# The low part of each weight chunk in two GpSimd instructions of 512 columns

## The diff under test

GpSimd's subtraction for a chunk is written as two instructions on columns 0 to 511 and 512 to 1023. The second one signals `lo_ready`; the counts that TensorE waits for stay as they were.

```diff
             def four(i):
                 for s in range(RING):
                     pool.wait_ge(hi_ready, i * RING + s + 1)
-                    nc.gpsimd.tensor_tensor(w_lo[:, s, :], w_raw[:, s, :], w_hi[:, s, :].bitcast(F32),
-                                            ALU.subtract).then_inc(lo_ready, 1)
+                    for half in (slice(0, CW // 2), slice(CW // 2, CW)):
+                        ins = nc.gpsimd.tensor_tensor(w_lo[:, s, half], w_raw[:, s, half], w_hi[:, s, half].bitcast(F32),
+                                                      ALU.subtract)
+                    ins.then_inc(lo_ready, 1)
             rounds(pool, N_CHUNKS // RING, four)
```

## What the kernel has to compute

```python
def _swiglu(xn, w_gate, w_up, w_down):
    return (jax.nn.silu(xn @ w_gate) * (xn @ w_up)) @ w_down
...
        x = x + _rms(m, g[1])
        f = _swiglu(_rms(x, g[2]), ffn_w_gate[i], ffn_w_up[i], ffn_w_down[i])
        x = x + _rms(f, g[3])
```

## The kernel as it stood

| | |
|---|---|
| time, median of 3 runs | 2971.45 us (2968.43 to 2975.7) |
| profiled execution: time, span | 2970.09 us, 2968.2 us |
| TensorE matmul busy (PE) | 2844.1 us, 96% |
| VectorE busy (DVE) | 1490.6 us, 50% |
| ScalarE busy (ACT) | 931.0 us, 31% |
| GpSimd busy (POOL) | 1128.6 us, 38%, 461 instructions |
| mean granted clock of TensorE | 0.971 |
| TensorE busy in 1400 to 1700 us | 300.00 of 300 us |
| TensorE busy in 1700 to 2000 us | 283.05 of 300 us |

### Its profile

How to read it: one execution, slowest core, us unless ns; L and a number is a source line. 1 busy time by engine, 2 the same in 40 slices (tenths; PEclk the granted TensorE clock), 3 DMA queues, 4 the chain that set the end, 5 groups by cost and what they waited for, 6 DMA issues and landing times.

```text
span 2968.2 us, 36120 instructions
## 1 busy us (share of the span) xinstructions
PE 2844.1 (96%) x13540; PEld 2363.5 (80%) x13540; DVE 1490.6 (50%) x2015; ACT 931.0 (31%) x1291; POOL 1128.6 (38%) x461
## 2 busy tenths in 40 slices
PE   6999999999999999998999999989999989999997
PEld 5888877888787888876888878977888878788886
DVE  4544547875765544037443057647443066564412
ACT  3333424663313222234222233323222231332222
POOL 1343224102342544432444433223444434344443
PEclk9999989999999999999999999989999999999998
DMA  7564223001232333331333322212333322233332
GB/s 260 171 191 144 65 81 118 29 22 57 78 94 63 113 99 94 104 112 57 99 99 99 100 84 77 65 52 84 93 98 99 102 79 97 78 100 94 96 99 92
DMA packets 106121, 284.95 MB, mean 96 GB/s; under 512 B 38669, under 2 KB 38797, under 8 KB 104675
## 3 DMA queue, kind: packets, MB, share of 16 engines
q1 hardware_dynamic: 99360, 257.64, 28.7%
q10 hardware_dynamic: 6643, 25.64, 2.4%
HBM read 280.98 MB, written 8.85 MB: 98 GB/s over the span
## 4 chain that ended last, share of the span: by engine, by line
issue 62%; POOL 24%; PE 12%; POOLq 1%; DVE 0%; DMA 0%; ACT 0%; ACTq 0%; DVEq 0%
POOL w_lo L576 24%; PE ps L422 4%; PE ps L424 4%; PE ps L423 4%; DMA hot<-in_onehot 0%; POOLq L575 0%; POOLq L165 0%; PE ps L590 0%; DVE x L2105 0%; DVE tmp L2099 0%; PE ps L467 0%; ACT w_hi L415 0%; PE ps L462 0%; PE ps L459 0%; ACTq L1216 0%
## 5 line engine op out<-in xcount | busy, mean ns | idle before, releaser
L576 POOL TENSOR_TENSOR w_lo<-w_raw,w_hi 128x1024 fp32r<-128x1024 f32 x452 | 1127.7, 2499 | 1826.2 <-ACT w_hi L415 1826.1
L422 PE MATMUL ps<-u_hi,w_hi 128*128 128x512 f32 x2240 | 891.3, 398 | 53.6 <-DVE u_lo L1909 35.0
L423 PE MATMUL ps<-u_lo,w_hi 128*128 128x512 f32 x2240 | 882.1, 394 | 0.0
L424 PE MATMUL ps<-u_hi,w_lo 128*128 128x512 f32 x2240 | 881.8, 394 | 0.0
L415 ACT ACTIVATE w_hi<-w_raw 128x1024 fp32r<-128x1024 f32 x452 | 474.7, 1054 | 817.9 <-PE ps L424 788.3
L422 PEld LDWEIGHTS ps<-u_hi,w_hi 128*128 128x128 f32 x2240 | 427.2, 191 | 150.8 <-DVE u_lo L1909 37.6
L423 PEld LDWEIGHTS ps<-u_lo,w_hi 128*128 128x128 f32 x2240 | 427.2, 191 | 89.6 <-issue 1.9
L424 PEld LDWEIGHTS ps<-u_hi,w_lo 128*128 128x128 f32 x2240 | 426.2, 190 | 90.0
L424 PE MATMUL ps<-h_hi,w_lo 128*128 128x512 f32 x704 | 278.4, 395 | 0.0
L422 PE MATMUL ps<-h_hi,w_hi 128*128 128x512 f32 x704 | 278.4, 395 | 0.0
L423 PE MATMUL ps<-h_lo,w_hi 128*128 128x512 f32 x704 | 278.3, 395 | 0.0
(11 more groups left out here) (288 smaller groups left out, 3358.6 us busy)
## 6 DMA issues: line engine op xcount, KB each, us to landing
w_raw<-in_stream SPq DMA_DIRECT2D x452, 512.0 KB, 3.6
late_ring<-in_ada_late ACTq DMA_DIRECT2D x32, 512.0 KB, 5.2
ada_ring<-in_ada SPq DMA_DIRECT2D x8, 1024.0 KB, 7.8
dilated_bias_rows<-dilated_bias SPq DMA_DIRECT2D x18, 244.1 KB, 5.7
band_a<-dilated_bias_rows SPq DMA_DIRECT2D x96, 28.0 KB, 2.0
x<-in_x SPq DMA_DIRECT2D x8, 256.0 KB, 5.7
bias_rows<-bias_scratch ACTq DMA_DIRECT2D x4, 512.0 KB, 7.6
out_yT<-x SPq DMA_DIRECT2D x8, 256.0 KB, 2.0
```

The costliest lines, as they stand in the source:

```text
L422: nc.tensor.matmul(o, w[0], v[0], start=start, stop=False)
L423: nc.tensor.matmul(o, w[0], v[1], start=False, stop=False)
L424: return nc.tensor.matmul(o, w[1], v[0], start=False, stop=stop)
L576: nc.gpsimd.tensor_tensor(w_lo[:, s, :], w_raw[:, s, :], w_hi[:, s, :].bitcast(F32), ALU.subtract).then_inc(lo_ready, 1)
```

## Expected

The prediction took TensorE to set the end where the change acts. From 2971.4 us it added 0.6 us for two w_lo waits and took off 2 us at stage boundaries, giving 2970 us, range 2962 to 2978.

## On the chip

The edit hardly moved the run time (-0.46%).

With the low parts in halves the kernel takes 2957.46 us (median of 6 runs, 2956.1 to 2962.14) against 2969.89 us of the kernel before, run beside it (6 runs, 2968.43 to 2975.7). The ratio is 0.9954 with a 95% interval of 0.9942 to 0.9965: about 12.4 us faster. The forecast of 2970 us and its range from 2962 us missed this.

A forecast was written before the change was run, and what follows sets the result against it.

The forecast's parts named there:

- TensorE bounds the kernel and GpSimd has slack: Steady state: a chunk lasts TensorE about 5.44 us, GpSimd's low part 2.40 to 2.62 us, with 1826 us idle on GpSimd.
- The forecast of 0.3 us for the second instruction: On GpSimd: if each second half cost 0.3 us more, 136 us of added busy time, all inside its idle time.
- The number of waits: TensorE's waits for w_lo: two places, 9.3 us before, each to grow by 0.3 us, so 0.6 us on the path.
- Casts are held until GpSimd ends and come free sooner: VectorE's 88 casts: each caught one ends about 1.3 us sooner, perhaps 90 us in all, but TensorE does not wait.
- TensorE waits for VectorE only at stage boundaries: VectorE is on the path only in 7 waits for u_lo at stage boundaries, 35.0 us in all.
- mostly dry there: At stage boundaries GpSimd has mostly run out of work, with the ring of four low-part slots full.
- the 2 us: Gain at stage boundaries: one caught instruction of 1.3 us in one or two of the seven u_lo waits, so -2 us.
- a gain of at most one catch at each boundary: Stage boundaries, the fast side: collisions released at every boundary would give 2960 us.

## Review

### Why the prediction was wrong

**The cause of the gain.** In the kernel before, a VectorE instruction that multiplies softmax probabilities in the latent attention was caught behind GpSimd's 2.37 us instruction in each head pair, took up to 1.85 us instead of 0.49 (eight of 64 did), and TensorE waited for it: 8.6 us in 9 waits. With halves it is held by the first half only, 1.27 us long, and takes 0.73 us; the waits fell to 1.8 us, and a head pair took 20.06 us instead of 21.03. Over the stage that is 138.78 to 130.81 us, 8.0 us of the 12.4 us. With only eight of the 452 chunks in halves the kernel already reached a ratio of 0.9973 (0.9962 to 0.9983), where the full change has 0.9954. With an instruction of 1016 columns and one of 8 for these chunks it gained nothing (1.0001), and with GpSimd's work for them left out but for 8 columns it gained the same 0.9973. So the main cause is shown: the hold of one multiply in each head pair, by the length of the instruction that holds it. In the traces of the two runs that relieved only these multiplies, two stretches behind the stage were about 3 us shorter together as well, with less time at TensorE's lower clock; this is seen in both traces and not tested by itself.

**TensorE bounds the kernel and GpSimd has slack: right.** The change added 114 us to GpSimd's busy time, and TensorE's waits for the low part grew only from 9.3 to 11.6 us. The forecast of 0.3 us for the second instruction is near the mean of 0.25 us that a chunk grew by, but the instruction by itself costs 0.14 us (2.54 against 2.40 us where VectorE was idle), and the rest is GpSimd being held in its turn. The number of waits was mis-sized: 8 instead of 2, 2.3 us instead of 0.6 us.

**Casts are held until GpSimd ends and come free sooner: right.** 90 us were forecast for the 88 casts, 88.6 us were measured (196.0 to 107.4). The close fit is partly luck: the 1.3 us that each caught cast was to gain would have made up to 114 us, and the mean gain was 1.0 us. What was not seen: 54.9 us came back in the subtraction right behind them, now caught by the second half. Neither mattered, as TensorE waits for none of the two.

**"TensorE waits for VectorE only at stage boundaries": this step failed.** The argument went from the most expensive held instruction (the feed-forward cast, off the path) to the longest wait in the list (u_lo, 35.0 us) and gave that wait 2 us. It became 0.6 us longer (35.6 us). The forecast took GpSimd to be mostly dry there, but it made one more low part at each of them, and before the change that caught an addition of the residual in four of the seven, for 0.79 to 1.38 us instead of 0.69. Halves moved these catches without removing them: the second half caught a later addition, for 0.99 us at four boundaries and 1.67 us at one. So the 2 us did not come. The list of TensorE's waits had the line that mattered a few rows below: 8.6 us for the multiply's result in 9 waits, in the middle of the latent attention and at no boundary. The multiplies take from 485 to 1848 ns where the median is 487, and here that spread was the mark of the hold. Nearly all of that wait could go, and nearly all of it went.

**The smaller part.** Splitting all but the eight chunks gave a ratio of 0.9987 (0.9976 to 0.9997), about 4 us. Its trace has two more releases of the same kind: 0.8 us at the end of the latent attention, where one chunk outside the eight had caught a multiply, and 0.9 us at the end of the differential attention, where VectorE's last low part took 2.19 us before and 1.10 us after and TensorE's wait fell from 3.3 to 2.2 us. The rest lies mostly at TensorE's clock. At the end of each convolution's first product TensorE paused, with 2.19 us from the start of one matmul to the next with whole chunks and 1.91 us with halves; behind the longer pause the granted clock fell to its lower level (1.2 instead of 2.4 GHz, a matmul record of 0.63 instead of 0.39 us) for 3.4 us. These places are 1.91 and 1.72 us shorter after, and also with only the convolutions' chunks in halves. But the pause alone does not decide it: in the eight traces a pause of 2.2 us was followed by such a stretch in 8 of 10 places and one of 1.9 us in none of 6. With the latent attention shortened, the first of the two places kept its pause of 2.2 us and had no half clock (13.46 instead of 15.05 us). And with only the convolutions' chunks in halves the whole kernel did not change measurably (0.9995, 0.9986 to 1.0004): at two layer ends a whole chunk now caught the residual's addition for 1.67 us where it had taken about 0.75 us, and TensorE waited 0.9 us more at each. So this part is seen in the traces and its cause is open: which instructions are caught at the boundaries, and where the half-clock stretches fall, depends on the timing of the whole program. No run holds that timing still.

**The range.** It was 2962 to 2978 us and rested on a gain of at most one catch at each boundary. With most of the multiply's wait of 8.6 us in the sum, it would have been centred near 2962 us.

**The rule behind the hold.** In the trace before, one such multiply started 0.82 us into GpSimd's instruction and ended 0.28 us after it, and of the feed-forward's 176 instructions that read a bank of PSUM and one operand in SBUF none was stretched (longest 693 ns, median 692, before; 692 and 691 after). The Trainium skill (SBUF — State Buffer, section "SBUF: two separate sides") states that GpSimd shares a pair of ports with those VectorE instructions that run in a 2-port mode or read two operands in SBUF, under an exclusive lock, taken by whoever starts first and held for the whole instruction. This case's traces agree in the main: with GpSimd's instruction of 2.37 us the multiply took 1.83 us, with a first half of 1.27 us it took 0.73 us, and with 1016 and 8 columns it was held as long as before (1.82 us). One detail is open: the multiply ended 0.28 us after the instruction that held it in all these cases, which is less than its own 0.49 us. No trace names the mode that an instruction runs in.

### What to carry to other kernels

When a long GpSimd instruction runs beside short VectorE ones on SBUF, look for VectorE lines whose longest time is far above the median (here 1848 against 487 ns), and then ask of each whether TensorE waits for it: the whole list of waits, not its first line. If one is on the path, cutting the GpSimd instruction cost 0.25 us of that engine's time on average per extra one, which came nearly free here, as TensorE's waits for GpSimd grew by only 2.3 us; in that stage it recovered all but 0.3 us of what the hold had cost. Cutting it only for the eight chunks beside that stage gave a ratio of 0.9973 where cutting all 452 gave 0.9954. A cut gives little where several VectorE instructions follow one another, since the second half catches the next one: the casts' 88.6 us came with 54.9 us more in the subtractions, and the seven waits at stage boundaries did not shrink in sum.

### What the runs showed of the hardware

- A hold goes from one instruction to the next, and both engines are held. With GpSimd busy back to back at a convolution's end, five whole chunks took 12.93 us and caught three VectorE instructions, which took 2.50 to 2.77 us each. In halves they took 14.7 us and caught six, which took 1.40 to 1.67 us each, and TensorE's pause for the end of that chain was only 0.3 us shorter. GpSimd's halves took up to 1.74 us beside them, against 1.29 us where VectorE was idle.
- Half-clock stretches that come or go are worth as much as the change's smaller effects. The first 2425 matmuls, with the same instructions on TensorE, took from 496.1 to 505.3 us in eight profiled executions. Where such differences matter, a stage is to be compared by its own start and end.
- Effects under 0.3% could not be added up: the convolutions' chunks alone gave 0.9995 and the other 372 alone 1.0005, both together 0.9987, each uncertain by about 0.001.
